# Picking the inputs of the first two experts with selection matrices on TensorE

**Profiler page.** The page is one execution under the profiler, slowest core; times in us unless marked ns, Lnnn a source line. Parts: engine busy times, 40 slices in busy tenths (PEclk is TensorE's granted clock), DMA queues, the critical chain, the costliest instruction groups (busy, mean ns, idle before and its releaser), DMA issues.

```text
span 1266.0 us, 20580 instructions
## 1 busy us (share of the span) xinstructions
PE 1157.0 (91%) x7926; PEld 1041.5 (82%) x7926; DVE 785.6 (62%) x988; ACT 544.9 (43%) x748; POOL 179.6 (14%) x212
## 2 busy tenths in 40 slices
PE   4999999999999999999998999998189999999970
PEld 3999999999999999999998989998066666666640
DVE  4347467375574664745837644434668888888846
ACT  4434232332332333323233232235158878878742
POOL 0012030030110300302003000101311211211103
PEclk9999999999999999999998999998589999999985
DMA  5252222221221312212221138634459999999946
GB/s 189 68 162 84 69 91 78 98 99 46 103 83 68 100 63 96 86 59 90 83 75 48 56 107 298 251 143 183 150 203 377 370 388 369 389 390 392 347 133 224
DMA packets 49996, 212.35 MB, mean 168 GB/s; under 512 B 7680, under 2 KB 10336, under 8 KB 37440
## 3 DMA queue, kind: packets, MB, share of 16 engines
q1 hardware_dynamic: 35104, 168.62, 37.1%
q0 software_dynamic: 9488, 34.97, 7.8%
q10 hardware_dynamic: 5360, 8.17, 1.8%
HBM read 191.08 MB, written 31.00 MB: 175 GB/s over the span
## 4 chain that ended last, share of the span: by engine, by line
PE 71%; DVE 9%; issue 7%; POOL 6%; ACT 3%; DMA 2%; ACTq 0%; SPq 0%; DVEq 0%; POOLq 0%
PE proj L633 22%; PE proj L1393 14%; PE wideB L1414 7%; PE proj L1025 6%; PE wideA L402 4%; PE proj L960 3%; PE wideB L396 3%; PE wideA L1376 2%; PE small L1025 2%; POOL qg L590 1%; PE small L436 1%; DVE wlo L645 1%; DMA xin<-in_x 1%; POOL decay L592 1%; POOL decay L588 1%
## 5 line engine op out<-in xcount | busy, mean ns | idle before, releaser
L633 PE MATMUL proj<-xnh,whi 128*128 128x288 f32 x1152 | 347.1, 301 | 7.0 <-DVE xnl L1990 6.9
L633 PE MATMUL proj<-xnl,whi 128*128 128x288 f32 x1152 | 346.1, 300 | 0.0
L633 PE MATMUL proj<-xnh,wlo 128*128 128x288 f32 x1152 | 344.6, 299 | 0.0
L633 PEld LDWEIGHTS proj<-xnh,whi 128*128 128x128 f32 x1152 | 217.2, 189 | 8.1 <-issue 6.3
L1488 DVE TENSOR_TENSOR elo<-eraw,ehi 128x2048 fp32r<-128x2048 f32 x96 | 218.6, 2278 | 0.0
L633 PEld LDWEIGHTS proj<-xnl,whi 128*128 128x128 f32 x1152 | 217.4, 189 | 0.0
L633 PEld LDWEIGHTS proj<-xnh,wlo 128*128 128x128 f32 x1152 | 217.1, 188 | 0.2
L1483 ACT ACTIVATE ehi<-eraw 128x2048 fp32r<-128x2048 f32 x96 | 183.0, 1908 | 0.0
L645 DVE TENSOR_TENSOR wlo<-wraw,whi 128x1024 fp32r<-128x1024 f32 x72 | 93.2, 1295 | 43.0 <-ACT whi L641 43.0
L1393 PE MATMUL proj<-ehi,xbh 128*80 128x512 f32 x256 | 103.4, 404 | 1.8 <-DVE xbl L1500 1.8
L641 ACT ACTIVATE whi<-wraw 128x1024 fp32r<-128x1024 f32 x72 | 75.8, 1052 | 67.9 <-PE proj L633 61.6
(11 more groups left out here) (322 smaller groups left out, 2110.8 us busy)
## 6 DMA issues: line engine op xcount, KB each, us to landing
wraw<-in_w_in SPq DMA_DIRECT2D x72, 512.0 KB, 3.3
eraw<-in_w_gate SPq DMA_DIRECT2D x28, 1024.0 KB, 8.9
eraw<-in_w_up SPq DMA_DIRECT2D x28, 1024.0 KB, 16.4
eraw<-in_w_down SPq DMA_DIRECT2D x28, 1024.0 KB, 13.1
wraw<-in_w_out SPq DMA_DIRECT2D x24, 512.0 KB, 4.4
scr_y<-yout SPq DMA_DIRECT2D x32, 320.0 KB, 11.8
grow<-scr_row POOLq DMA_DIRECT2D x8, 640.0 KB, 4.2
scr_gate<-gate ACTq DMA_DIRECT2D x16, 288.0 KB, 2.1
```

The lines of the kernel that those rows point to most:

```text
L633: mm = pe.matmul(out, w[:, kc, :], x[:, kc, hh * HALF:(hh + 1) * HALF], start=(j == 0), stop=(j == 23))
```

**Timings so far.**

- median of three runs: 1277.64 us (1265.27 to 1280.11)
- the profiled execution: 1268.01 us, span 1266.0 us
- TensorE busy: 1157.0 us, 91% of the span
- VectorE busy: 785.6 us, 62%
- ScalarE busy: 544.9 us, 43%
- GpSimd busy: 179.6 us, 14%
- mean granted TensorE clock: 0.963 of full speed
- share of the chain that ended last: TensorE 71%, VectorE 9%, GpSimd 6%, ScalarE 3%, DMA 2%

**Task.**

```python
def hier_moe(xn, w_rg, b_rg, w_re, b_re, w_gate, w_up, w_down):
    t = xn.reshape(-1, D_MODEL)                       # 576 x 1024, normalized
    lg = t @ w_rg + b_rg                              # 4 groups, the largest is taken
    ...
    le = (t @ w_re + b_re).reshape(-1, N_GROUPS, EXPERTS_PER_GROUP)
    ...                                               # the two largest of 8 in the group
    def step(acc, xs):
        wg, wu, wd, c = xs                            # 1024x256, 1024x256, 256x1024
        hdn = jax.nn.silu(t @ wg) * (t @ wu)
        return acc + c[:, None] * (hdn @ wd), None
    acc, _ = lax.scan(step, acc0, (w_gate, w_up, w_down, combine.T))
```

**Change tried.** For experts 0 and 1 VectorE builds ten matrices of 128 x 80, one for each expert and unit of tokens: a token's row has a one in the column of its place if the token goes to this expert. TensorE multiplies the tokens by these matrices in float32, summed over the five units, so that the rows come out turned, where `rows_turned` left them. GpSimd still scatters all rows, and gathers from expert 2 on. A wait for the scatter is added ahead of the first `silu_gate`, whose output lies where the tokens lay. The row of counting numbers in the constants grows from 40 to 80, and two semaphores become one.

```diff
+            link(dve.tensor_copy(ranks[:, :, :], earlier[:, :, 0:2].rearrange("p u e -> p e u")))
+            for b in range(2):
+                for u in range(UNITS):
+                    ins = dve.tensor_scalar(picks[:, b, u, :], misc[:, M_IOTA:M_IOTA + BR], ranks[:, b, u:u + 1],
+                                            r32[0][:, u, b:b + 1], ALU.is_equal, ALU.mult)
+                ins.then_inc(pick_set, 1)
             link(dve.tensor_reduce(total, proj[1][:, 0:UNITS * E].rearrange("p (u e) -> p e u", e=E), X, ALU.add))
...
             def between():
-                if not last:
+                if first:
+                    picked_rows(pe, 1)
+                elif not last:
                     rows_turned(pe, b + 1, 1 - k)
...
+        def picked_rows(pe, b):
+
+            pe.wait_ge(pick_set, b + 1)
+            wait(pe, e_xl, b)
+            pe.wait_ge(x_scaled, 2 * UNITS)
+            for c in range(KC):
+                for u in range(UNITS):
+                    v = tn[:, u, :].rearrange("s (p c) -> s c p", c=KC)
+                    mm = pe.matmul(wideA[:, c * P:c * P + BR], v[:, c, :], picks[:, b, u, :], start=(u == 0),
+                                   stop=(u == UNITS - 1))
+            mm.then_inc(e_xt, 1)
+
         def phase4_tensor(pe):
-            rows_turned(pe, 0, 0)
+            picked_rows(pe, 0)
...
+            if isinstance(b, int) and b == 0:
+                act.wait_ge(spread_rows, 16 * 2 * UNITS)
             act.activation(hgate[k][0:BR, :], proj[k][0:BR, 0:DE], ACT.Silu).then_inc(e_silu, 1)
...
-            for b in range(3):
+            for b in range(2, 3):
                 rows_in(b)
```

More of the change, by code:

```diff
@@ L65 @@
 DEC_STEPS, DEC_ACTS = 11, 7
-R_PAIRS, R_GAP, R_PLACES, ROUTE_STEPS = 23, 25, 32, 61 + (TOK - 1) // BR
+R_PAIRS, R_GAP, R_PLACES, ROUTE_STEPS = 23, 25, 33, 62 + (TOK - 1) // BR
 C_ID, C_UPPER, C_FIRST, C_ONES, C_BEFORE, C_LEVEL = (P * k for k in range(6))
 C_MISC = C_LEVEL + P * (LEVELS + 1)
-M_VALID, M_ALOG, M_DT, M_RBIAS, M_IOTA, M_PLACE, M_END = 0, 5, 13, 21, 57, 97, 98
+M_VALID, M_ALOG, M_DT, M_RBIAS, M_IOTA, M_PLACE, M_END = 0, 5, 13, 21, 57, 57 + BR, 58 + BR
 CONSTS = C_MISC + M_END
@@ L260, in encoder_layer @@
         brow = sb(p3, "brow", [P, 3, OVER])
+        p3.close()
+        p3 = area(AT_RAW[2] + EW)
+        ranks = sb(p3, "ranks", [P, 2, UNITS])
+        p3.close()
+        p3 = area(AT_XB + 2 * D + 2 * KC * BR)
+        picks = sb(p3, "picks", [P, 2, KC, BR])
         p3.close()
@@ L785, in encoder_layer @@
                                                                  ("p3_in", "route", "route_act", "route_pe", "zero_set", "zero_out"))
-        spread_rows, spare_out, xb_zero = sem("spread_rows"), sem("spare_out"), sem("xb_zero")
+        spread_rows, pick_set, xb_zero = sem("spread_rows"), sem("pick_set"), sem("xb_zero")
         e_w, e_wd = ([sem(f"e_{n}{r}") for r in range(RING)] for n in ("w", "wd"))
@@ L1370, in rows_turned @@
         def rows_turned(pe, b, k, arrived=None):
-            pe.wait_ge(*(arrived or (e_x[k], 8 * (b - k) + 16)))
+            pe.wait_ge(*(arrived or (e_x[k], 8 * (b - k))))
             wait(pe, e_xl, b)
@@ L1717, in spare_zeroed @@
                 sp.dma_start(scr_y[at((2 * i + (EXPERTS - 2 + j)) * BR, BR), :], scr_rows[SLOTS:ROWS, :])\
-                  .then_inc(spare_out, 16)
+                  .then_inc(zero_out, 16)
             sp.wait_ge(zero_out, 16)
@@ L1758, in _ @@
                 out_load(2 * KC + k, k)
-            sp.wait_ge(spare_out, 16 * OVER)
+            sp.wait_ge(zero_out, 16 * (OVER + 1))
             with sp.Fori(KC + 1, KC + KC // 2) as j:
@@ L1912, in _ @@
             pool.wait_ge(o_kept, 1)
-            pool.wait_ge(spare_out, 16 * OVER)
+            pool.wait_ge(zero_out, 16 * (OVER + 1))
             for c in range(UNITS):
@@ L2088, in spread @@
         return np.broadcast_to(np.asarray(row).reshape(1, -1), (P, np.asarray(row).size))
-    iota = spread(np.arange(40, dtype=np.float32))
+    iota = spread(np.arange(BR, dtype=np.float32))
     consts = np.concatenate([table, valid, spread(a_log[0]), spread(dt_bias[0]),
```

**Effect.** Run time went up by 1.2%.

The changed kernel took 1290.99 us, median of four runs (1289.87 to 1294.91), against 1278.39 for the kernel before, median of its four. The ratio is 1.0121 with a 95% interval of 1.008 to 1.0162. It is 12.6 us slower, and lies outside the forecast range.

The account below looks back on a forecast made before the run. TensorE's own work was taken to bound the kernel from the first expert's product on. Starting it 9.6 us earlier, less 7.7 for expert 1's picking, left 2 to 4 us less: 1272 us, range 1259 to 1281.

Parts of the forecast that it names:

- the price of a picking's record: Pickings on TensorE: 80 records, each 0.107 us at full clock or about 0.18 at half, so 8.6 to 14.4 us.
- The gain at the start: First expert's product: starts near 913 instead of 922.62, 9.6 us earlier, with scatter and gather out of that start.
- The up to 2 us more: Expert 0's first twelve products: up to 2 us more saved if they run at full clock; they took 4.80 us.
- The strongest way to the other side: Expert 1's picking: clock stays at half as TensorE waits for VectorE, 14.4 us for 0.85, about 1282 us; no own chance.
- The eleven VectorE operations: VectorE's router chain: eleven small added operations at about 0.2 us each cost 2.2 us, ending about 912 instead of 909.78.
- the later scatter: Scatter of the rows to DRAM: two microseconds later, ending about 918, before anything needs it.
- the small balance: Whole kernel: 9.6 us gained at the start, 7.7 lost to expert 1's picking, leaving 2 us, up to 2 more.
- The chance of 0.94: Whole kernel: 0.94 for a time within 2%, 0.03 for faster and 0.03 for slower by over 2%.

**Why the prediction was wrong.**

The prediction expected 2 to 4 us less, at 1272 us; measured were 12.6 us more, at 1290.99.

**Main cause.** The picking of expert 1 stands in the middle of expert 0's products, on TensorE's path, and costs 18.93 us where turning gathered rows cost 0.85. With that one picking taken out and expert 1 gathered through DRAM as before, the kernel took 1273.31 us, 17.7 less. It is that long because each of its 80 records loads, as weights, every eighth column of the tokens, and such a record took about 0.24 us at full clock and at half. With the pickings kept and only the columns read in order, so that the features came in another order, the kernel took 1276.69 us, 14.3 less, and the second picking 8.89 us. The clock has its share in that: the first picking, at half clock throughout, fell only from 19.36 to 17.37 us, and with neighbouring columns the clock stayed at full through the second.

**The step that failed: the price of a picking's record.** The forecast took it from the router's float32 products, 0.107 us at full clock, and put it at 0.18 at half, so a picking was put at 8.6 to 14.4 us, and the one on the path at 8.6. Measured were 19.36 and 18.93 us. The router's weights are neighbouring columns; the picking's are spread by eight, and the forecast gave both one price. With neighbouring columns a record took 0.111 us at full clock and a picking 8.89 us, close to the forecast 8.6. The half-clock price was low for neighbouring columns too: it was scaled with the columns that are multiplied, from 0.36 us for 160 to 0.18 for 80, but 80 took 0.217 and the router's 36 took 0.204 (3.26/16).

The Trainium skill, page "TensorE: Matmul & The Clock Gate", section "LDWEIGHTS (loading the stationary operand)", puts the time of a load at columns / 1.2 in ns, by the column count alone; for 128 columns that is an estimate of 107 ns. The pace of the router's records at full clock, 0.107 us, and of neighbouring columns, 0.111, agree with it. The load records themselves, 192 ns, do not, and neither do spread columns, with a pace of 0.238 us and load records of 334 ns at full clock. The page "Advanced Engine Details and Errata" of the Trainium skill, section "Memory Cachelines", says that accesses which each touch another 16-byte line of SBUF pay a penalty; columns 32 bytes apart do that, and this case's 0.238 against 0.111 us at full clock goes the same way. No run here tests the line as the reason.

**The gain at the start was 3.9 us, not 9.6.** The forecast let VectorE's router chain set the start of the first expert's product, near 913. In the changed kernel the first picking ended later than that chain, and the split of the rows into a high and a low part waited 5.45 us for it. The rest of the step was right: with neighbouring columns and TensorE's clock raised by dense products beforehand, the split followed VectorE's chain at once, and the first product started at 923.19, 17.2 us behind VectorE's first operation on the routing product (905.96). Before it was 26.6 (896.07 to 922.62), so 9.3 us earlier. The up to 2 us more that the first twelve products would have gained at full clock did not come: they ran at half, in 5.38 us.

**The strongest way to the other side had the right place and half of the reason.** It named the clock staying at half through expert 1's picking, with 14.4 us for it and 1282 us in all. The clock was at 0.50 for most of it. But a higher clock alone would not have made it shorter: with dense products ahead, the granted clock was 1.00 at the start of either picking, the records there were 0.238 us apart all the same, the clock then fell to 0.50 while TensorE was busy with them, and the kernel took 1291.35 us, no better. Nor do neighbouring columns alone do much: at half clock a picking still took 17.37 us. Both together give the 8.89. The half clock also cost some 1.5 us in expert 0's products around the picking (11.14 against 9.65 us).

**What held.** With only expert 0's rows picked, the kernel took 1273.31 us, a ratio to the kernel before of 0.9964 (0.9935 to 0.9992), so taking scatter and gather out of the start is worth something. The eleven VectorE operations made the router's chain 2.5 us longer (16.2 from its first operation to its last, 13.7 before), against the forecast 2.2, and the later scatter delayed nothing. With neighbouring columns and the dense products, so that both pickings cost about 9 us, the kernel took 1273.56 us and could not be told from the kernel before (0.9985, 0.9947 to 1.0024), in keeping with the small balance that the forecast had drawn. The chance of 0.94 for a time within 2% came true, but 2% is some 25 us here, so that says nothing for the sum.

**What to carry to other kernels.**

Before a product is priced from another one's rows, compare the address patterns of their weights, not only their shapes: here every eighth column instead of neighbours doubled a record at full clock, and raising the clock gave none of it back. At half clock the same step cost little (0.242 against 0.217 us), so two prices that look alike at half clock can be far apart at full. Work that replaces a wait is free only while the engine would have waited; expert 0's picking filled idle time and gained about 4 us, and expert 1's, put between products that were the path, lost 18. Where a trace shows an engine at half clock, run the same work once at full clock before the clock is blamed.

**What the hardware showed that was not expected.**

- A float32 product whose weights are 128 rows by 128 columns, 32 bytes apart, had its records 0.238 us apart at a granted clock of 1.00 and at 0.50; with neighbouring columns a record took 0.111 and 0.217 us.
- Spread columns alone do not explain a doubled record. The turning of gathered rows also loads every eighth column as weights, 80 rows of 128, and its eight records took 0.85 us at full clock, 0.106 each. Its load records are longer than those of a turning with neighbouring columns (a median of 206 ns, against 140 for the 128-row turnings before the router at full clock), but the pace does not show it. It loads fewer rows, and it is a transpose, with one record where a float32 product has two. Which of these makes the difference was not tried.
- TensorE was busy throughout the pickings with spread columns, and with dense products ahead the granted clock still fell from 1.00 to 0.50 within both of them; with neighbouring columns it stayed at 1.00 through a picking of 8.89 us. What makes the difference was not found.
- The router's products ran at half clock throughout in the traces of the changed kernel and of the four edited ones, and mostly at full in all three traces of the kernel before. What decides that in a run was not found.
